# Block 2's attention by pairs of heads, its values turned after the projection, and unsplit conditioning panels

**Trace summary.** The page is one execution under the profiler, slowest core; times in us unless marked ns, Lnnn a source line. Parts: engine busy times, 40 slices in busy tenths (PEclk is TensorE's granted clock), DMA queues, the critical chain, the costliest instruction groups (busy, mean ns, idle before and its releaser), DMA issues. The chain is left out here.

```text
span 2399.8 us, 34397 instructions
## 1 busy us (share of the span) xinstructions
PE 2309.5 (96%) x13625; PEld 1995.3 (83%) x13639; DVE 1770.7 (74%) x1695; ACT 1388.3 (58%) x1384; POOL 20.1 (1%) x42
## 2 busy tenths in 40 slices
PE   7999999999999999999999999999989999899998
PEld 7899899999889788888888888888866885768887
DVE  5766565558765889888988898889877757546774
ACT  6465555546464677777777777777753322744442
POOL 0000000000000000000000000000001000000010
PEclk9999999999999999999999999999999999999999
DMA  6234566654243599989998999899980220025400
GB/s 260 106 135 166 194 255 248 237 206 176 106 141 141 212 371 360 366 335 372 359 374 334 375 358 374 335 373 358 374 314 36 88 88 18 1 73 114 113 1 19
DMA packets 81797, 531.80 MB, mean 222 GB/s; under 512 B 16935, under 2 KB 17224, under 8 KB 17480
## 3 DMA queue, kind: packets, MB, share of 16 engines
q1 hardware_dynamic: 81528, 528.95, 59.4%
q10 hardware_dynamic: 144, 1.05, 0.1%
HBM read 528.91 MB, written 1.05 MB: 221 GB/s over the span
## 5 line engine op out<-in xcount | busy, mean ns | idle before, releaser
L2401 DVE TENSOR_TENSOR ring_low<-ring,M_high 128x2048 fp32r<-128x2048 f32 x336 | 760.8, 2289 | 107.0 <-ACT M_high L1360 102.7
L1360 ACT ACTIVATE M_high<-ring 128x2048 fp32r<-128x2048 f32 x336 | 633.3, 1912 | 8.0 <-DMA ring<-panels 7.4
L485 PE MATMUL ps<-M_high,xe_parts 128*128 128x512 f32 x1344 | 448.7, 397 | 0.0
L485 PEld LDWEIGHTS ps<-M_high,xe_parts 128*128 128x128 f32 x1344 | 252.4, 188 | 51.9 <-DVE xe_parts L2413 0.2
L485 PE MATMUL ps<-ring_low,xe_parts 128*128 128x512 f32 x672 | 261.9, 390 | 0.0
L2273 DVE TENSOR_TENSOR W_low<-ring,W_high 128x2048 fp32r<-128x2048 f32 x66 | 150.1, 2291 | 108.5 <-ACT W_high L1360 108.4
L485 PE MATMUL ps<-h_parts,ring_low 128*128 128x256 f32 x704 | 199.8, 284 | 0.0
L485 PE MATMUL ps<-h_parts,B_high 128*128 128x256 f32 x1024 | 188.7, 286 | 3.0 <-DVE ring_low L2043 1.9
L1360 ACT ACTIVATE W_high<-ring 128x2048 fp32r<-128x2048 f32 x66 | 124.8, 1907 | 97.6 <-PE ps L485 97.6
L485 PE MATMUL ps<-M_high,hid_high 128*128 128x512 f32 x448 | 176.1, 393 | 3.4 <-DVE hid_low L2407 3.4
L485 PE MATMUL ps<-M_high,hid_low 128*128 128x512 f32 x448 | 174.4, 389 | 0.0
(11 more groups left out here) (302 smaller groups left out, 4805.7 us busy)
## 6 DMA issues: line engine op xcount, KB each, us to landing
ring<-panels SPq DMA_DIRECT2D x496, 1024.0 KB, 4.8
arena<-rpb SPq DMA_DIRECT2D x32, 64.0 KB, 8.3
cst<-consts SPq DMA_DIRECT2D x1, 1632.0 KB, 12.3
xT<-x SPq DMA_DIRECT2D x1, 1024.0 KB, 4.9
cT<-ctx SPq DMA_DIRECT2D x1, 1024.0 KB, 8.3
arena<-dft SPq DMA_DIRECT2D x1, 1024.0 KB, 14.9
y<-xT ACTq DMA_DIRECT2D x1, 1024.0 KB, 3.9
proj<-w SPq DMA_DIRECT2D x1, 512.0 KB, 6.8
```

Of the source, the lines that this page charges most:

```text
L485: return nc.tensor.matmul(o, w, m, start=start, stop=stop, skip_group_check=skip)
L1360: return nc.scalar.activation(o, i, fn, **kw)
L2401: V.tensor_tensor(wide_low(q, 0, PW), ring[:, (q % RING) * PW:(q % RING + 1) * PW], moe_high(q, 0, PW).bitcast(F32), ALU.subtract).then_in ...
```

**Old kernel.**

- median of 3 runs: 2400.2 us (2397.79 to 2402.92)
- profiled execution, its own time: 2401.97 us
- its span: 2399.8 us
- TensorE busy: 2309.5 us (96%)
- VectorE busy: 1770.7 us (74%)
- ScalarE busy: 1388.3 us (58%)
- GpSimd busy: 20.1 us (1%)
- mean granted TensorE clock: 0.992 of full speed
- dense layer of block 1: about 240 to 540 us
- layer 0 attention of block 2: about 2045 to 2108 us
- layer 1 attention of block 2: about 2290 to 2368 us

**Reference program.**

```python
def adaln(cond, w, b):
    m = jnp.matmul(jax.nn.silu(cond), w) + b
    return jnp.split(m, 3, axis=-1)
...
    def one_block(q_blk):
        sc = jnp.einsum('bqkgd,bnkd->bkgqn', q_blk, k_all).astype(jnp.float32) * scale
        p = jax.nn.softmax(sc, axis=-1).astype(v_all.dtype)
        return jnp.einsum('bkgqn,bnkd->bqkgd', p, v_all)
...
        s_ctx = jnp.einsum('bqhd,bchd->bhqc', q_blk, k_ctx).astype(jnp.float32) * scale
        p = jax.nn.softmax(jnp.concatenate([s_loc, s_ctx], axis=-1), axis=-1)
        p_loc = p[..., :nk].astype(v.dtype)
        p_ctx = p[..., nk:nk + n_ctx].astype(v.dtype)
        return (jnp.einsum('bhqn,bqnhd->bqhd', p_loc, vg)
                + jnp.einsum('bhqc,bchd->bqhd', p_ctx, v_ctx))
```

**Patch.** Three parts. (1) The attentions work on 16 pairs of heads per layer: the scores of the two heads use the upper and lower 64 rows in layer 1, and the two heads' outputs go to the upper and lower 64 partitions of one PSUM tile. The product with the values follows the transposes of the same pair. In layer 0 the division moves to VectorE; in layer 1 the first head's stays there and the second's goes to ScalarE. The padding of the queries is gone. (2) The values of panel 2 are projected like the keys and then turned by four transposes and a VectorE copy. (3) The conditioning panels aren't split; eight float32 products of 32-column stationary tiles go to four column groups, and a product with a sum of unit vectors (`cond_pick`) turns and adds the groups. Two more of these panels move to the end of the dense stage.

```diff
-    _pair = 2 <= _f < ADA
+    _pair = 2 <= _f < ADA - 1
...
-DENSE += [("down", FSTEP - 1), ("cond", 2 * ADA - 2), ("cond", 2 * ADA - 1)]
+DENSE += [("down", FSTEP - 1)] + [("cond", 2 * ADA - 4 + _n) for _n in range(4)]
...
                 def conditioning(p, n):
-                    o = bank(2)[0:4, (n % 2) * S:(n % 2 + 1) * S]
+                    landed(p)
                     for k in range(KD):
-                        high, low = W(p, k * S, (k + 1) * S)
-                        mm(o, cond_parts[:, 4 * k:4 * k + 4], high, k == 0, False)
-                        last = mm(o, cond_parts[:, 4 * k:4 * k + 4], low, False, k == KD - 1)
+                        g = 32 * (k % 4)
+                        last = mm(bank(ada_bank(n // 2))[g:g + 32, (n % 2) * S:(n % 2 + 1) * S],
+                                  cond_wide[:, 32 * k:32 * k + 32], slot(p, k * S, (k + 1) * S), k < 4, k >= 4)
...
                     for c in range(4):
-                        last = nc.tensor.transpose(bank(3)[:, (4 * j + c) * 4:(4 * j + c) * 4 + 4],
-                                                   ada_rows(j)[:, c * P:(c + 1) * P], cst[0:4, K_ID:K_ID + 4])
+                        last = mm(bank(3)[:, (4 * j + c) * 2:(4 * j + c) * 2 + 2], ada_rows(j)[:, c * P:(c + 1) * P],
+                                  cond_pick[:, 0:2], True, True)
...
+                def values_turned():
+                    pe.wait_ge(sem("qk_swap_taken"), 6 * layer + 5)
+                    for tb in range(4):
+                        last = nc.tensor.transpose(bank(6)[:, tb * P:(tb + 1) * P],
+                                                   proj[:, C_V * 512 + tb * P:][:, 0:P], K(K_ID))
+                    last.then_inc(sem("qk_swapped"), 1)
...
-                    elif p == 2:
-                        for k in range(KD):
-                            mm3(bank(b), W2(k * 256, k * 256 + P), X(k, 0, 512), k == 0, k == KD - 1)
-                        for tb in range(4):
-                            for k in range(KD):
-                                last = mm3(bank(b + 1)[:, tb * P:(tb + 1) * P], X(k, tb * P, (tb + 1) * P),
-                                           W2(k * 256 + P, (k + 1) * 256), k == 0, k == KD - 1)
...
-                    mm(bank(b)[:, 0:S], u["q"], u["k"][:, 0:S], True, True)
-                    last = mm(bank(6 + i % 2)[:, 0:S], u["q"], u["k"][:, S:512], True, True)
-                last.then_inc(sem("scores_ready"), 1)
+                for half in range(2):
+                    o = score_bank(layer, i, half)
+                    if layer == 0:
+                        keys = slice(u["first"], 512)
+                        q = Q_STACK[2 * u["c"] + half][:, u["at"]:u["at"] + P]
+                        mm(o[:, 0:u["keys"]], q, K_STACK[half][:, keys], True, False)
+                        last = mm(o[:, 0:u["keys"]], q, K_LOWS[half][:, keys], False, True)
+                    else:
+                        r = half_rows(half)
+                        last = mm(o, u["q"](r), u["k"](r), True, True)
+                    last.then_inc(sem("scores_ready"), 1)
...
+                    for c in range(nch):
+                        for half in range(2):
+                            last = mm(bank(OUT_BANKS[layer] + i % 2)[half_rows(half), 0:P], u["v"](c, half),
+                                      probsT(layer, i, half)[:, c * P:(c + 1) * P], c == 0, c == nch - 1)
+                    last.then_inc(sem("o_ready"), 1)
...
+                for i in range(PAIRS + 1):
+                    if i + 1 < PAIRS:
+                        scores(layer, us, i + 1)
+                    if i >= 1:
+                        turned(i - 1)
+                        weighed(i - 1)
...
+                def divided(i):
+                    act.wait_ge(sem("probs_sum_inverted"), i + 1)
+                    pr = probs(1, i, 1)[:, 0:512]
+                    f(pr, pr, ACT.Copy, scale=stat_of(3, i, 1)).then_inc(sem("second_probs_ready"), 1)
...
+                for i in range(PAIRS + 2):
+                    if i < PAIRS:
+                        for half in range(2):
+                            lowest(i, half)
+                    if 1 <= i <= PAIRS:
+                        for half in (1, 0) if layer else (0, 1):
+                            divided(i - 1, half)
...
+                    if i >= 2:
+                        gated(i - 2)
```

More of the change, by code:

```diff
@@ L297, in ada_rows, with ada_bank @@
         def ada_rows(j):
-            return arena[0:4, 8704 + (j % 2) * 512:9216 + (j % 2) * 512]
+            return arena[:, 8704 + (j % 2) * 512:9216 + (j % 2) * 512]
+        def ada_bank(j):
+            return 1 if j == ADA - 1 else 2
+        cond_wide = arena[:, 8192:8448]
+        cond_pick = arena[:, 8448:8480]
         TAPS = (proj[:, 4096:6144], arena[:, 2048:4096])
@@ new lines, in attention_pairs, with grouped, neighbour @@
+        def attention_pairs(layer):
+            ps_ = []
+            def grouped(c, stream, qt, kind):
+                first = 0 if stream == 0 or layer else 2
+                at = stream * S + qt * P
+                ps_.append(dict(
+                    kind=kind, keys=256 if stream else 512, c=c, at=at, first=stream * S,
+                    q=lambda r: proj[r, (C_Q + c) * 512 + at:][:, 0:P],
+                    k=lambda r: proj[r, C_K * 512:(C_K + 1) * 512],
+                    v=lambda n, half: proj[:, C_V * 512 + (first + n) * P + half * 64:][:, 0:64],
+                    mask=lambda half: K(K_WIN + qt * S, S).rearrange("p (r c) -> p r c", r=4),
+                    sink=lambda half: c + 4 * half,
+                    gate=proj[:, (C_G + c) * 512 + at:][:, 0:P],
+                    y=yT[:, c * 512 + at:][:, 0:P]))
+            def neighbour(c, qt):
+                ps_.append(dict(
+                    kind="neighbour", keys=512,
+                    q=lambda r: proj[r, (C_NQ + c) * 512 + qt * P:][:, 0:P],
+                    k=lambda r: proj[r, (C_NK + c) * 512:(C_NK + c + 1) * 512],
+                    v=lambda n, half: proj[:, (C_NV + 2 * (c // 2)) * 512 + n * S + c % 2 * P + half * 64:][:, 0:64],
+                    mask=lambda half: arena[:, ((2 * c + half) * 2 + qt) * S:((2 * c + half) * 2 + qt + 1) * S]
+                    .rearrange("p (r c) -> p r c", r=4)[:, :, ::-1],
+                    gate=proj[:, (C_HG + c) * 512 + qt * P:][:, 0:P],
+                    y=yT[:, (4 + c) * 512 + qt * P:][:, 0:P]))
@@ L375, in attention_units @@
             if layer == 0:
                 for c in range(4):
[L377 to L380, removed]
+                    for stream in range(2):
+                        for qt in range(2):
+                            grouped(c, stream, qt, "plain")
             else:
                 for c in range(4):
-                    for half in range(2):
-                        for qt in range(2):
-                            gqa(c, half, qt, 0, "window")
@@ L386, in attention_units @@
-                for h in range(8):
                     for qt in range(2):
-                        neighbour(h, qt)
-            return us
-        ATTEND_BANKS = ((2, 6, 0), (0, 2, 4))
+                        grouped(c, 0, qt, "window")
+                for c in range(4):
+                    for qt in range(2):
+                        neighbour(c, qt)
+            return ps_
+        PAIRS = 16
+        SCORE_BANKS = ((2, 6), (0, 2))
+        TURN_BANKS = (0, 4)
+        OUT_BANKS = (4, 6)
@@ L395, in qk_turns, with score_bank, unit, pair @@
+        def score_bank(layer, i, half):
+            return bank(SCORE_BANKS[layer][i % 2] + half)
+        def unit(layer, i, half):
+            return 2 * (PAIRS * layer + i) + half + 1
+        def pair(layer, i):
+            return PAIRS * layer + i + 1
+        def half_rows(half):
+            return slice(half * 64, half * 64 + 64)
         def qk_turns(layer):
@@ L404, in qk_root, with probs, probsT, scores_sb @@
             return arena[:, 9216:9728] if i % 2 else rstd[:, :]
[L406 to L413, removed]
+        def probs(layer, i, half):
+            return arena[:, (4096 if layer else 0) + (i % 2 * 2 + half) * 520:][:, 0:520]
+        def probsT(layer, i, half):
+            return arena[:, (6656 if layer else 4096) + (i % 2 * 2 + half) * 512:][:, 0:512]
+        def scores_sb(i, half):
+            return hT[:, (i % 2 * 2 + half) * 520:][:, 0:520]
+        def stat_of(row, i, half):
+            at = 4 * row + i % 2 * 2 + half
+            return stat[:, at:at + 1]
         hN_high = over("hN_high", at_yT, 0, 2048)
@@ L1131, in swap @@
                     if i >= 2:
-                        pe.wait_ge(sem("qk_swap_taken"), 5 * layer + i - 1)
+                        pe.wait_ge(sem("qk_swap_taken"), 6 * layer + i - 1)
                     c = chunks[i][0]
@@ L1253, in hyena @@
                 inverse(1, 0)
-                first_units = attention_units(0)
-                for i in range(2):
-                    scores(0, first_units, i)
```

(164 more changed lines are left out.)

278 lines of the change are left out of this document (68 added, 210 removed).

**After the run.** The edit saved 1.4% of the run time.

The changed kernel takes 2366.0 us (median of 4 runs, 2364.0 to 2368.3) where the kernel before takes 2401.2 us beside it: a ratio of 0.9855, with a 95% interval of 0.9838 to 0.9873, 35 us less. It lies in the forecast range, 10 us above the forecast. The profiled span is 2364.9 us, TensorE is busy for 2262.4 us (96%, as before), VectorE for 1715.0, ScalarE for 1337.2 and GpSimd for 13.1 us.

The account below looks back on a forecast made before the run. TensorE, at 96% of the span, was taken to bound the kernel wherever nothing else is the limit. Savings of 15 + 13 + 3 + 10 + 7 = 48 us, less 4 for new waits, gave 2356 us, range 2340 to 2378.

Parts of the forecast that it names:

- Conditioning: First block's dense stage: fp32 products in four column groups take 21 us for 45, about 8 given back; net 15 less.
- Two heads' scores and outputs overlap: Attentions: two heads should overlap, as block 1's stick attention takes 1.68 us for 16 passes, over 2.6 one after another.
- Layer 1: Attention of layer 1: 4.9 us a pair becomes 4.1, 13 us saved over 16 pairs; 3.6 us padding wait goes too.
- Outputs that follow their own transposes wait for ScalarE's copies: Layer 1's attention: about 1.1 us of waiting for ScalarE's copies, within the 4.1 us expected for a pair.
- Layer 0: Attention of layer 0: ScalarE bounds, VectorE has room; moving the divisions there and pairing saves about 10 us of 63.
- Values: Value projections: 96 narrow products per layer become 24 wide and four transposes; 5 us per layer, 7 in all.
- 4 us for new waits: Whole kernel: 4 us taken back from the summed 48 us of savings for new waits.

**Why the prediction was right, and where its sum was off.**

The forecast was 2356 us, with a range of 2340 to 2378; the kernel takes 2366.0 where it took 2401.2. The main cause of the 35 us is TensorE time taken off in a kernel whose TensorE is 96% busy. About 27 us of it come from small matmul tiles placed in different parts of the array, where they run side by side: 12 in conditioning, and 15 in the two attentions. In the attentions this holds by the timeline and is not shown for all of the 15: layer 0 also had its divisions moved to VectorE, and some 2 us of layer 1 come from the padding that is gone. The values give 10 us by other means, fewer and wider products, and 1.7 us went to a lower clock. Conditioning shows the side-by-side running best. It gives 12.0 us by itself. With the same products all in one group of 32 columns, the 384 passes took 86.6 us in place of 24.9, and the kernel 2430.8 us, slower than before. "TensorEngine Tiling (Array Packing)" of the Trainium skill, under Tiling Modes, has four independent tiles of 128x32; the 3.5-fold here agrees.

The forecast's nearness is in part luck: three terms were 14 us too high together (conditioning 3, layer 1 6, layer 0 5), and two misses the other way, the values by 3 and the new waits by 2, hid a third of that.

- *Conditioning: fp32 passes in four column groups, 21 us for 45, 8 us given back by turns and the late panels; net 15.* Right in mechanism. The passes took 24.9 us, the turns 11.4 in place of 4.9, which makes 13.6 us by busy time, and 12.0 us was gained. (The three figures of the forecast make 16, not 15.)
- *Two heads' scores and outputs overlap, read from an attention of block 1 whose products already alternate halves of the array.* Right. A pair of heads in layer 1 stands where two units were, each one head with 128 queries. Its scores take 1.06 us from start to start where two units needed 1.73, and its outputs 1.02 where they needed 1.90; the output products of both layers take 33.3 us for 63.7. For the scores the timeline is all there is, no run changed them. When one head's outputs were issued after the other's, 16 records took 1.58 us in place of 1.09, and the kernel 9 us more.
- *Layer 1: 4.9 us a pair before, 4.1 after, 13 us saved, and 3 more from the padding.* This is the term that was mis-sized most: 10.1 us came in place of 16. The pair after was estimated well, 3.91 us. The pair before was put too high: the timeline has 4.51 us for two units, and the window of 20 us from which 4.9 was read gives it too, 143 records and 32 to a pair, 4.5 us. The outputs were overpriced: eight products at 284 ns, the busy time of their group by its count, make 2.27 us, and from start to start they take 1.90; scores and transposes were priced right (1.73 and 0.88). That is 0.39 us x 16, 6 us of gain that wasn't there. Of the 3.6 us in which TensorE waited for GpSimd's padding, 2.1 came: the first transposes start 7.2 us after the last projection in place of 9.3, since TensorE, begun earlier, waits 1.4 and 1.9 us for VectorE. The pairs' 16 x 0.60 us and these 2.1 make 11.7; the missing 1.6 fits a longer spell at the lower clock in the first pairs, about 10 us for 7 before.
- *Outputs that follow their own transposes wait for ScalarE's copies.* Right, sized 1.1 us for a measured 0.74 a pair. Across both layers TensorE stood idle 20.8 us for it. With the outputs put one pair behind, a pair of layer 1 took 3.36 us and the kernel 2352.4. So the pairs, which gave 15 us, left nearly as much again there.
- *Layer 0: ScalarE bounds, VectorE has room, so moving the divisions saves 10.* Half: 4.7 us. This is the second term that was mis-sized. ScalarE was relieved (17.3 to 12.8 of 20 us busy), but the same wait came back in another place. Before, TensorE stood idle 8.9 us in front of the transposes, until ScalarE had divided; now it stands idle 9.2 us in front of the outputs, until ScalarE has copied. At the start of the stage come 2.0 us of waiting for VectorE and 1.8 for its divisions, and the clock is then at its lower level for some 3 us (0.75 and 0.82 over two windows of 4 us), where the kernel before had full clock. When the outputs were put one pair behind, layer 0 gained only 2.7 us more: TensorE then waited 7.9 us for VectorE's divisions, 3.0 of them at the second pair and about 0.8 once in every four pairs. What the moved division and what the paired outputs gave in this layer was not measured apart.
- *The second head's division in layer 1 on ScalarE.* The prediction gave it no price, and it has none: with it back on VectorE the pair took 3.92 us. The row of outputs, scores, transposes and copies sets the pair, and either engine has the division done in time.
- *Values: 5 us a layer, 7 in all.* Too low in the changed kernel: by the traces 4.7 and 5.2 us, 10 in all, so VectorE took nothing back. Alone the part gave 4.8 and 4.5 us by the trace and 6.6 by the medians; some 1.5 us of the difference is the lower clock in layer 0's output projection.
- *4 us for new waits.* More than was found outside the attentions, whose new waits lie within their own terms: 1.7 us in layer 0's output projection, where the clock was at its lower level for about 3.5 us.

TensorE's waits in layer 0's attention, before (2036 to 2105 us), then in the changed kernel (2019 to 2084 us), and windows of the changed kernel at its start:

```profile
PE ps L1290 <- ACT arena L1360: 8.9, 15, 1.1
```

```profile
PE ps L504 <- ACT arena L1393: 9.2, 15, 0.7
...
PE ps L504 <- DVE yT L2786: 2.0, 1, 2.0
PE ps L1313 <- DVE arena L2817: 1.8, 2, 1.4
```

```profile
2032.00:2036.00 4.00, 2.05 (x18) 1.60 (x16) 3.76 (x8) 1.72 (x6) 0.00 (x0) 0.75 0.00 0
2036.00:2040.00 4.00, 3.26 (x30) 2.85 (x28) 3.69 (x10) 2.00 (x6) 0.00 (x0) 0.82 0.00 0
```

Windows of the changed kernel at layer 0's output projection, and at the beginning of layer 1's attention:

```profile
2084.00:2086.00 2.00, 2.00 (x8) 1.59 (x9) 2.00 (x5) 2.00 (x7) 0.00 (x0) 0.80 0.04 8
2086.00:2088.00 2.00, 2.00 (x6) 1.63 (x5) 2.00 (x5) 2.00 (x6) 0.00 (x0) 0.50 0.00 0
2088.00:2090.00 2.00, 2.00 (x9) 1.56 (x9) 2.00 (x6) 2.00 (x3) 0.00 (x0) 0.84 0.00 0
...
2264.00:2266.00 2.00, 1.13 (x4) 0.30 (x4) 1.86 (x9) 1.52 (x5) 0.37 (x2) 1.00 0.00 0
2266.00:2268.00 2.00, 0.62 (x3) 0.62 (x4) 1.82 (x8) 1.63 (x5) 0.37 (x2) 0.53 0.00 0
2268.00:2270.00 2.00, 1.35 (x7) 0.95 (x5) 1.83 (x9) 1.21 (x3) 0.00 (x0) 0.50 0.00 0
2270.00:2272.00 2.00, 1.96 (x18) 1.63 (x18) 0.36 (x1) 2.00 (x5) 0.37 (x2) 0.50 0.00 0
2272.00:2274.00 2.00, 2.00 (x7) 0.50 (x5) 0.29 (x1) 0.01 (x1) 0.00 (x0) 0.50 0.04 8
2274.00:2276.00 2.00, 1.92 (x10) 1.52 (x8) 1.74 (x7) 0.64 (x2) 0.00 (x0) 0.50 0.00 0
```

In the second stretch the clock goes from full to half (1.2 GHz) at 2266 us, when TensorE had been busy for 1.1 of 2 us, and stays there for some 10 us. The first two pairs, from the first transposes at 2267.38 to the third pair's at 2278.69, take 11.3 us where two later ones take 7.8: 3.5 us. The kernel before has such a stretch in the same place, 2288 to 2294 us at 0.50, so most of that is no new loss.

**What to carry to other kernels.**

Small tiles pay only when products that follow each other closely are spread over several row or column groups; strict rotation was not needed with two in a row for each group. The same products in one group turned a gain of 12 us into a loss of over 50. When an engine that never stood idle gets shorter work, look at what it hands to another and takes back within the same step: here one more step of distance was worth 13.6 us, while moving a division between two engines that both had time was worth nothing. Take the length of a step before from two starts in the timeline, not from a sum of groups.

**What the runs showed of the hardware that was not expected.**

- The order of products over the column groups mattered less than expected. Two products in a row for each group of 32 columns cost no more than the groups in rotation (25.3 and 24.9 us for 384 records), and four in a row for each group of 64 columns took 1.51 us from start to start for 16 records, between 1.02 for alternating ones and the 1.90 of the kernel before, whose products used all columns. How products wait for their group was not seen directly.
- A float32 product with a tile of 128x128 and only 2 moving columns still cost 119 ns a record, 11.4 us for 96, more than the 65 ns of a 256-column record in four groups.
- A wait of 2.2 us on TensorE ahead of layer 0's output projection is in the trace of every kernel that was run. The lower clock followed it in the five whose values are turned after the projection (the projection then took 47.9 to 48.1 us) and not in the three without (46.4 to 46.5 us). Each trace is one execution, and the mean granted clock of the kernel before varied from 0.987 to 0.993 over nine runs, so the split may be chance. What decides it stayed open.
